# Experts 12 to 29 of a mixture-of-experts layer: one weight transfer per expert instead of two

## The chip, the cores and the metric

The kernel runs on one core of a Trainium2 chip, as one program of some 19,600 instructions. The metric is the device time of one execution in microseconds (us). Three executions of the kernel before took 1038.89, 1039.69 and 1040.97 us; the median is 1039.69 us.

## The reference, cut to what matters

Two transformer layers run on 256 tokens of width 1024, in float32. The second ends in a mixture of 32 experts: each token goes to two of them, and each expert is a gated block of hidden width 512.

```python
def hierarchical_moe(h, w_group, b_group, w_router, b_router, w_gate, w_up, w_down):
    ...
    def expert_block(args):
        e, rows_tok, rows_w = args
        xb = tok[rows_tok]
        a = xb @ w_gate[e]
        u = xb @ w_up[e]
        y = (jax.nn.silu(a) * u) @ w_down[e]
        return (y * rows_w[:, None].astype(y.dtype)).astype(tok.dtype)
    ...
x = x + hierarchical_moe(rmsnorm(x, norm2_g[i]), ...)
return rmsnorm(x, final_g)
```

The three matrices of an expert (gate and up 1024 x 512, down 512 x 1024) are 6.29 MB together, 201 MB for all 32.

## The kernel before, in words

Everything ahead of the experts takes some 610 us: the first layer, the second layer's mixer, the routing. Then the experts are taken one after the other, 0 to 31. Each works on at most 32 of its tokens (CAP); tokens beyond that go to a loop at the end, which this input leaves out.

The weights lie in memory as `w_exp[expert]`, 128 rows (one for each SBUF partition) of 3 x 4096 floats: gate, up, down. A row of gate and up together has 32 KB, one of down alone 16 KB, all three 48 KB. In SBUF the tile `sb_ring` has seven slots of 16 KB a partition. In the steady part two sets of three slots (ITEM_SLOTS, line 421: slots 4, 5, 6 and slots 0, 1, 2) take turns, so that at any time one expert is worked on while the next is being loaded. Expert 11 (SPARE_ITEM) and parts of others go to tiles that have fallen free elsewhere, and are fetched long before.

All of these transfers are asked for by the SyncE queue (SP), whose program is one list in order. For one expert of the steady part it is `load_item` (L681): wait until the gate and up products of the expert two places ahead are done (semaphore item_gu_made), ask for gate and up in one transfer (`load_pair`, L679, 4 MB); wait until the down products of that same expert are done (item_down_made), ask for down (`load_part`, L673, 2 MB). SP's waits hold up nothing but the requests that follow in its list. Experts 12 and 13 use the same function with another distance (behind=2), because expert 11 doesn't use the ring.

TensorE's part for one expert is `item` (L1596): wait for gate and up; 64 matmuls for the gate and up products (L473, "gu" below); gather the next expert's tokens (L456); turn the products and the token rows (L462, L484); scatter the previous expert's result to its tokens (L508); wait for the down weights (L1626); 32 matmuls for the down products (L493). ScalarE and VectorE copy and activate in between (L2003 to L2021, L2956 to L2964).

The last experts differ. After expert 29's `item`, TensorE makes 16 matmuls for the final norm's gains (L1682) into the same PSUM banks that the gate and up products use, and waits until ScalarE has copied them out (L1684; the two copies are L2029). Only then comes expert 30 (L1686), whose weights are fetched by `load_item` once more (L784). Expert 31's up matrix is in SBUF long before; its gate comes in three parts (L789), asked for when expert 29's gate and up products are done, and its down in two (L791). Then follow the final norm and the stores.

```python
            for k in range(2):
                load_item(k, SPARE_ITEM + 1 + k, 2)
            with sp.Fori(0, (N_EXP - SPARE_ITEM - 5) // 2) as i:
                for k in range(2):
                    load_item(k, 2 * i + SPARE_ITEM + 3 + k)
            load_item(0, LAST - 1)
```

Of the kernel before, what the change touches and what calls it, by code (L numbers as in the profile page):

```python
# [126 lines left out]
def since(stage, n):  # L127

    return PLACE.get(stage, (stage, 0))[1] + n
# [23 lines left out]
def two_layer_program(nc, dram, dump=None):  # L153
    with ExitStack() as ctx:
        sig = Signals(nc, ctx)

        def sb(name, *shape, dt=F32):
            return ctx.enter_context(nc.sbuf_tensor("sb_" + name, [P, *shape], dt))[:]
# [3 lines left out]
        ring = sb("ring", SLOTS, 4096)  # L162
# [78 lines left out]
        JOBS = [(b, kind, half) for b in range(NB) for kind in range(2) for half in range(2)]  # L241
        N_JOB = len(JOBS)
        turned = lambda q, part: sum(b + 1 for b, _, _ in JOBS[:q]) + part
        FIRST_TURN = 10
        FILL_STEPS = FIRST_TURN + 2 * N_JOB
# [175 lines left out]
        ITEM_SLOTS = ((4, 5, 6), (0, 1, 2))  # L421
        FIRST_SLOTS, SECOND_SLOTS = (3, 4, 5), (1, 0, 2)
        SPARE_ITEM = 11
# [9 lines left out]
        LAST = N_EXP - 1  # L433
# [7 lines left out]
        def gate_up_tiles(slots):  # L441

            return [[ring[:, slot, k * DE:(k + 1) * DE] for k in range(KT)] for slot in slots[0:2]]
# [129 lines left out]
        def _(sp):  # L573
            sp.dma_start(x.rearrange("p b n -> p (b n)"), dram["x"].rearrange("p b n -> p (b n)")).then_inc(sig("x_loaded"), 16)
            sp.dma_start(cols, dram["cols"]).then_inc(sig("cols_loaded"), 16)
            for n, what in enumerate(stream):
                slot, use = where[what]
# [3 lines left out]
                kind, i = what  # L581
# [87 lines left out]
            def load_part(par, expert, n, slot, signal=None):  # L669

                src = dram["w_exp"][expert].rearrange("p i n -> p (i n)")[:, n * 4096:(n + 1) * 4096] if isinstance(expert, int) \
                    else dram["w_exp"][bass.ds(expert, 1)].rearrange("e p i n -> p (e i n)")[:, n * 4096:(n + 1) * 4096]
                sp.dma_start(ring[:, slot, :], src).then_inc(sig(signal or f"item{par}_{n}_loaded"), 16)  # L673

            def load_pair(expert, slot, signal):

                item = dram["w_exp"][expert].rearrange("p i n -> p (i n)") if isinstance(expert, int) \
                    else dram["w_exp"][bass.ds(expert, 1)].rearrange("e p i n -> p (e i n)")
                sp.dma_start(ring[:, slot:slot + 2, :].rearrange("p s n -> p (s n)"), item[:, 0:8192]).then_inc(sig(signal), 16)  # L679

            def load_item(par, expert, behind=1):  # L681

                sp.wait_ge(sig("item_gu_made"), expert - behind)
                load_pair(expert, ITEM_SLOTS[par][0], f"item{par}_0_loaded")
                sp.wait_ge(sig("item_down_made"), expert - behind)
                load_part(par, expert, 2, ITEM_SLOTS[par][2])
# [90 lines left out]
            for expert in range(7, SPARE_ITEM):  # L777
                load_item(1 - expert % 2, expert)
            for k in range(2):
                load_item(k, SPARE_ITEM + 1 + k, 2)  # L780
            with sp.Fori(0, (N_EXP - SPARE_ITEM - 5) // 2) as i:
                for k in range(2):
                    load_item(k, 2 * i + SPARE_ITEM + 3 + k)
            load_item(0, LAST - 1)  # L784

            sp.wait_ge(sig("item_gu_made"), LAST - 1)
# [10 lines left out]
            with sp.If(n_over > 0):  # L797
                with sp.Fori(0, n_over) as i:
                    sp.wait_ge(sig("over_next"), i + 1)
                    expert = sp.value_load(table_i[0:1, bass.ds(i, 1)], min_val=0, max_val=N_EXP - 1)  # L800
# [26 lines left out]
        def _(pe):  # L827
# [574 lines left out]
            def project_seven(name):  # L1402

                slot, sums_slot, _, banks = MIXED[name]
                made, copied = name + "_product", name + "_copied"
                mix_weights(slot)
                w, ws = mix_quarter(slot), four_sums(sums_slot)
                main, p2, p5, p3 = (mixed_out(bank) for bank in banks)

                def product(out, left, right, start):  # L1410

                    for i in range(2):
                        for k in range(KT // 2):
                            m = pe.matmul(out[:, i, :], left[:, k, i * P:(i + 1) * P], right[:, k, :], start=start and i == 0 and k == 0,  # L1414
                                          stop=(k == KT // 2 - 1), skip_group_check=True)
                    m.then_inc(sig(made), 1)

                product(main, w[:, K_LO, 0], hT[:, K_LO, TOK[0]], True)
                product(p2, w[:, K_HI, 0], hT[:, K_HI, TOK[0]], True)
                pe.wait_ge(sig("mix_sums_ready"), since("mix_sums_ready", 1))  # L1420
                pe.wait_ge(sig(name + "_sums"), since(name + "_sums", 1))
                pe.wait_ge(sig(copied), since(copied, 1))
                product(main, ws[:, 1], mix_sums[:, 1], False)
                pe.wait_ge(sig("four_ready"), since("four_ready", NB))
                product(p5, ws[:, 0], mix_sums[:, 0], True)
                pe.wait_ge(sig(copied), since(copied, 2))
                product(main, ws[:, 2], mix_sums[:, 2], False)
                product(p3, ws[:, 3], hT[:, K_HI, TOK[1]], True)
                pe.wait_ge(sig(copied), since(copied, 3))
                product(main, w[:, K_HI, 1], mix_sums[:, 3], False)  # L1430
# [165 lines left out]
            def item(par, n, tiles, gu_loaded, down_slot, down_loaded, first=False):  # L1596

                pe.wait_ge(sig("hg_ready"), n + 1)
                for name, count in gu_loaded:
                    pe.wait_ge(sig(name), count)  # L1600
                if first:
                    for i in range(4):
                        m = item_gate_up(tiles, range(2 * i, 2 * i + 2))
                        if i < 3:
                            m.then_inc(sig("first_tiles_used"), 1)
                        else:
                            m.then_inc(sig("item_gu_made"), 1)
                else:
                    item_gate_up(tiles).then_inc(sig("item_gu_made"), 1)
                pe.wait_ge(sig("picked"), n + 2)  # L1610
                gather(1 - par).then_inc(sig("gathered"), 1)
                pe.wait_ge(sig("gu_part_ready"), n + 1)
                if not first:
                    pe.wait_ge(sig("pickT_ready"), n)
                turn_products()
                turn_picks(par).then_inc(sig("gate_up_turned"), 1)
                if not first:
                    pe.wait_ge(sig("down_out"), n)
                pe.wait_ge(sig("rows_part_ready"), n + 2)
                turn_item_rows(1 - par).then_inc(sig("item_rows_turned"), 1)  # L1620
                if not first:
                    for b in range(NB):
                        to_tokens(1 - par, n - 1, b)
                pe.wait_ge(sig("act_ready"), n + 1)
                pe.wait_ge(sig("hg_ready"), n + 2)
                pe.wait_ge(sig(down_loaded[0]), down_loaded[1])  # L1626
                (spare_down() if down_slot is None else item_down(down_slot)).then_inc(sig("item_down_made"), 1)

            def to_tokens(par, n, b):

                pe.wait_ge(sig("pickT_ready"), n + 1)
                pe.wait_ge(sig("down_out"), n + 1)
                scatter(par, b)

            def ring_item(par, slots, n, turn):

                gu_turn, down_turn = (turn, turn - 1) if slots == 0 else (turn + 1, turn + 2)
                item(par, n, gate_up_tiles(ITEM_SLOTS[slots]), [(f"item{slots}_0_loaded", 16 * gu_turn)],
                     ITEM_SLOTS[slots][2], (f"item{slots}_2_loaded", 16 * down_turn))

            def last_item(par, n):

# [34 lines left out]
            item(1, SPARE_ITEM, SPARE, [("spare_loaded", 96)], None, ("spare_down_loaded", 80))  # L1677
            with pe.Fori(0, 9) as i:
                for slots in range(2):
                    ring_item(slots, slots, 2 * i + SPARE_ITEM + 1 + slots, i + 5)  # L1680
            for k in range(KT):
                m = pe.matmul(ps[:, 2 * (1 - k // 4), (k % 4) * P:(k % 4 + 1) * P], spread(cols[:, C_FIN2 + k], 1, P), ident, start=True, stop=True)  # L1682
            m.then_inc(sig("gains_made"), 1)
            pe.wait_ge(sig("gains_read"), since("gains_read", 2))  # L1684

            ring_item(0, 0, LAST - 1, 14)  # L1686
            pe.wait_ge(sig("table_ready"), since("table_ready", 1))
            n_over = pe.value_load(table_i[0:1, 16:17], min_val=0, max_val=16)
            last_item(1, N_EXP - 1)
# [19 lines left out]
        def _(act):  # L1709
# [229 lines left out]
            def main_copies(name):  # L1939

                _, _, first, banks = MIXED[name]
                made, copied = name + "_product", name + "_copied"
                for after, (half, b) in ((1, (0, 0)), (3, (0, 1)), (5, (1, 1))):
                    act.wait_ge(sig(made), since(made, after))
                    act.activation(mixed_home(first, half, b), mixed_out(banks[0]), ACT.Copy).then_inc(sig(copied), 1)
# [1245 lines left out]
```

## Time and profile before

| what | value |
|---|---|
| median of three executions | 1039.69 us |
| the profiled execution's own time | 1039.11 us |
| its span, first to last instruction | 1037.3 us |
| TensorE busy | 913.6 us (88% of the span) |
| VectorE, ScalarE busy | 508.6 us, 238.2 us |
| hardware DMA queue (q1) | 24368 packets, 287.69 MB, 67.9% of 16 engines' span |

The profile is of one execution on the chip. All times in it are counted from the first instruction, so its rows end at 1037.3; the 1.8 us up to the execution's own time lie around the span. A busy TensorE in it is not TensorE at full speed: it has a granted clock of its own, given per stretch.

### The profile page before, as it was taken

The page shows a single profiled execution, that of the slowest core. Times are in us where ns is not written, and L with a number is a line of the kernel's source. Part 1 is how long each engine was busy: PE and PEld are TensorE (multiplying, and loading weights), DVE is VectorE, ACT ScalarE, POOL GpSimd, SP SyncE. Part 2 cuts the span into 40 slices and gives each one's busy share as a digit, 9 for nine tenths or more (in the row PEclk, how much of TensorE's full clock was granted, in tenths as well). Part 3 has the DMA queues.
Part 4 walks back from the last instruction along what each step waited for, and adds up shares of the span by engine and source line. Part 5 has one row for each costly group of instructions (what it writes and reads, how often), then busy time and mean ns, then how long its engine had stood idle before and what let it go on. Part 6 is the DMA issues. An engine that isn't in the chain of part 4 may idle for free.

```text
span 1037.3 us, 19561 instructions
## 1 busy us (share of the span) xinstructions
PE 913.6 (88%) x8288; PEld 612.6 (59%) x8288; DVE 508.6 (49%) x1276; ACT 238.2 (23%) x499; POOL 4.7 (0%) x11
## 2 busy tenths in 40 slices
PE   9999999999999999999999998677867767686776
PEld 7986467864489999644696455333533433343344
DVE  4894546678785555567668474221322212221222
ACT  2015223461221111000412042221222112211223
POOL 0100000000000000000000000000000000000000
PEclk9999999999999999999999999988998888888899
DMA  9744330035244444653256999999999999999995
GB/s 366 273 177 177 131 115 2 2 157 203 104 182 163 162 163 170 281 206 134 82 203 285 361 354 436 424 428 435 428 429 425 437 432 428 428 433 433 428 425 226
DMA packets 24426, 288.54 MB, mean 278 GB/s; under 512 B 2864, under 2 KB 4656, under 8 KB 9904
## 3 DMA queue, kind: packets, MB, share of 16 engines
q1 hardware_dynamic: 24368, 287.69, 67.9%
q8 instruction: 46, 0.75, 0.3%
q14 instruction: 12, 0.10, 0.0%
HBM read 286.63 MB, written 1.05 MB: 277 GB/s over the span
## 4 chain that ended last, share of the span: by engine, by line
PE 47%; DMA 27%; DVE 5%; issue 1%; ACT 1%; ACTq 0%; SPq 0%; DVEq 0%
DMA sb_ring<-w_exp 27%; PE ps L1317 12%; PE ps L473 8%; PE ps L1355 6%; PE ps L1414 2%; PE ps L1233 2%; PE ps L1473 2%; PE ps L1303 1%; PE ps L1393 1%; PE ps L1192 1%; PE ps L1185 1%; PE ps L493 1%; PE ps L1439 1%; PE ps L831 1%; PE ps L1099 1%
## 5 line engine op out<-in xcount | busy, mean ns | idle before, releaser
L473 PE MATMUL ps<-sb_ring,sb_own 128*32 128x256 f32 x1920 | 150.8, 473 | 102.0 <-DMA sb_ring<-w_exp 100.7
L473 PEld LDWEIGHTS ps<-sb_ring,sb_own 128*32 128x32 f32 x1920 | 75.2, 135 | 174.2 <-DMA sb_ring<-w_exp 108.6
L2960 DVE TENSOR_TENSOR sb_own<-sb_own,ps 128x128 f32<-128x128 f32 x32 | 9.2, 288 | 303.2 <-ACT sb_own L2003 303.2
L1317 PE MATMUL ps<-sb_nsa,sb_ring 128*128 128x128 f32 x640 | 74.7, 275 | 0.0
L1317 PEld LDWEIGHTS ps<-sb_nsa,sb_ring 128*128 128x128 f32 x640 | 73.1, 192 | 0.0
L493 PE MATMUL ps<-sb_ring,sb_own 128*32 128x256 f32 (+1 forms) x1024 | 60.1, 375 | 3.8 <-DVE sb_own L2960 2.7
L2014 ACT ACTIVATE sb_own<-ps 128x256 f32<-128x256 f32 x32 | 12.3, 385 | 197.7 <-PE ps L473 197.7
L1317 PE MATMUL ps<-sb_hT,sb_ring 128*128 128x128 f32 x480 | 56.9, 275 | 0.0
L1317 PEld LDWEIGHTS ps<-sb_hT,sb_ring 128*128 128x128 f32 x480 | 55.3, 192 | 0.1
L849 PE MATMUL ps<-sb_ring,sb_hT 128*128 128x512 f32 (+1 forms) x128 | 50.6, 549 | 0.0
L493 PEld LDWEIGHTS ps<-sb_ring,sb_own 128*32 128x32 f32 x1024 | 31.5, 109 | 29.4 <-issue 12.1
L1355 PE MATMUL ps<-sb_ring,sb_raw 128*128 128x512 f32 x86 | 42.0, 592 | 0.0
L2010 ACT ACT_TABLE_LOAD x30 | 38.5, 1283 | 0.5
L849 PEld LDWEIGHTS ps<-sb_ring,sb_hT 128*128 128x128 f32 x128 | 23.8, 190 | 24.1 <-issue 22.4
L456 PE MATMUL ps<-sb_merge,sb_own 128*32 128x256 f32 x512 | 34.9, 380 | 2.2 <-issue 1.0
L508 PE MATMUL ps<-sb_own 32*128 32x256 f32 (+1 forms) x528 | 36.7, 393 | 0.0
L2021 ACT ACTIVATE sb_own<-ps 128x256 f32<-128x256 f32 x31 | 11.9, 384 | 100.9 <-PE ps L493 97.8
L1912 ACT ACTIVATE sb_raw<-ps 128x256 f32<-128x256 f32 x30 | 11.6, 385 | 87.5 <-PE ps L1317 87.5
L1355 PEld LDWEIGHTS ps<-sb_ring,sb_raw 128*128 128x128 f32 x86 | 16.3, 190 | 20.6 <-issue 20.6
L462 PE MATMUL ps<-sb_cols,sb_own 128*128 128x128 f32 x128 | 27.2, 294 | 0.8 <-ACT sb_own L2014 0.5
L508 PEld LDWEIGHTS ps<-sb_own 32*128 32x128 f32 x528 | 23.4, 184 | 6.1 <-issue 5.4
L456 PEld LDWEIGHTS ps<-sb_merge,sb_own 128*32 128x32 f32 x512 | 16.6, 110 | 14.7 <-issue 2.0
(615 smaller groups left out, 1491.7 us busy)
## 6 DMA issues: line engine op xcount, KB each, us to landing
sb_ring<-w_exp SPq DMA_DIRECT2D x26, 4096.0 KB, 23.6
sb_ring<-w_exp SPq DMA_DIRECT2D x33, 2048.0 KB, 22.8
sb_ring<-w_in SPq DMA_DIRECT2D x13, 2048.0 KB, 8.8
sb_ring<-w_gu SPq DMA_DIRECT2D x11, 2048.0 KB, 8.8
sb_ring<-w_dn SPq DMA_DIRECT2D x10, 1024.0 KB, 6.9
sb_ring<-w_out SPq DMA_DIRECT2D x4, 2048.0 KB, 8.2
sb_ring<-w_exp SPq DMA_DIRECT2D x7, 1024.0 KB, 10.9
sb_ring<-w_exp SPq DMA_DIRECT2D x10, 512.0 KB, 7.6
```

The lines of the kernel that those rows point to most:

```text
L456: m = pe.matmul(ps[group(j), 0, 0:256], pick[par][:, b, :], xn[:, b, j * 256:(j + 1) * 256], start=(b == 0), stop=(b == NB - 1))
L462: m = pe.transpose(ps[:, bank, c * P:(c + 1) * P], part[:, c * P:(c + 1) * P], ident)
L473: m = pe.matmul(ps[group(j), 2, 0:256], hgT[:, k, :], w[j // 2][k][:, (j % 2) * 256:(j % 2 + 1) * 256], start=(k == 0), stop=(k == KT - 1))
L493: m = pe.matmul(out[group(q), pieces, :], actT[:, f, :], w[:, pieces, f, q, :], start=(f == 0), stop=(f == 3))
L508: m = pe.matmul(acc[:, q, b, at], pickT[par][group(q), b, :], down_part[group(q), at], start=False, stop=stop, skip_group_check=True)
L849: m = pe.matmul(ps[:, (n + 2) % 4, 0:width], hT[:, k, b * P:(b + 1) * P], w[:, k, 0:width], start=(k == 0), stop=(k == KT - 1))
L1233: m = pe.matmul(ps[:, bank, :], left[:, k, :], right[:, k, :], start=start and k == 0, stop=(k == KT // 2 - 1), skip_group_check=True)
L1317: m = pe.matmul(out[:, i, :], w[:, k, i * P:(i + 1) * P], h[:, k, :], start=start and i == 0 and k == 0, stop=(k == KT // 2 - 1), skip_gro ...
L1355: m = pe.matmul(ps[:, SUM_BANK[j], :], *terms[j], start=(n == 0), stop=(n == N_FC - 1), skip_group_check=True)
L1414: m = pe.matmul(out[:, i, :], left[:, k, i * P:(i + 1) * P], right[:, k, :], start=start and i == 0 and k == 0, stop=(k == KT // 2 - 1), s ...
L1473: m = pe.matmul(ps[:, 4 + 2 * b + half, :], src[:, k % NHT, b * P:(b + 1) * P], w[:, k, :], start=first and k == tiles[0], stop=last and k ...
L2010: act.activation(stat[:, 15:16], cols[:, C_EPS:C_EPS + 1], ACT.Silu)
```

## The change

Experts 12 to 29 (eighteen) are fetched by a new function, `load_whole`: one transfer of 6 MB in rows of 48 KB, into the three slots of the set at once, with one semaphore. It is asked for after both waits, when the gate and up products and the down products of the expert two places ahead are done. TensorE then waits for the whole expert before its gate and up products, and no longer before its down products. Expert 30 is still fetched in two transfers, and expert 31 in its five parts.

```diff
+            def load_whole(par, expert, behind=1):
+
+                item = dram["w_exp"][expert].rearrange("p i n -> p (i n)") if isinstance(expert, int) \
+                    else dram["w_exp"][bass.ds(expert, 1)].rearrange("e p i n -> p (e i n)")
+                slot = ITEM_SLOTS[par][0]
+                sp.wait_ge(sig("item_gu_made"), expert - behind)
+                sp.wait_ge(sig("item_down_made"), expert - behind)
+                sp.dma_start(ring[:, slot:slot + 3, :].rearrange("p s n -> p (s n)"), item).then_inc(sig(f"item{par}_0_loaded"), 16)
...
             for k in range(2):
-                load_item(k, SPARE_ITEM + 1 + k, 2)
+                load_whole(k, SPARE_ITEM + 1 + k, 2)
             with sp.Fori(0, (N_EXP - SPARE_ITEM - 5) // 2) as i:
                 for k in range(2):
-                    load_item(k, 2 * i + SPARE_ITEM + 3 + k)
+                    load_whole(k, 2 * i + SPARE_ITEM + 3 + k)
             load_item(0, LAST - 1)
...
-                pe.wait_ge(sig(down_loaded[0]), down_loaded[1])
+                if down_loaded:
+                    pe.wait_ge(sig(down_loaded[0]), down_loaded[1])
...
-            def ring_item(par, slots, n, turn):
+            def ring_item(par, slots, n, turn, whole=False):
...
-                     ITEM_SLOTS[slots][2], (f"item{slots}_2_loaded", 16 * down_turn))
+                     ITEM_SLOTS[slots][2], None if whole else (f"item{slots}_2_loaded", 16 * down_turn))
...
-                    ring_item(slots, slots, 2 * i + SPARE_ITEM + 1 + slots, i + 5)
+                    ring_item(slots, slots, 2 * i + SPARE_ITEM + 1 + slots, i + 5, whole=True)
...
-            ring_item(0, 0, LAST - 1, 14)
+            item(0, LAST - 1, gate_up_tiles(ITEM_SLOTS[0]), [("item0_0_loaded", 16 * 14)], ITEM_SLOTS[0][2], ("item0_2_loaded", 16 * 4))
```

## Rows read from the trace of the kernel before

**Rows 1.** The page: DMA busy in 40 slices, and the chain by engine and line.

```profile
DMA  9744330035244444653256999999999999999995
GB/s 366 273 177 177 131 115 2 2 157 203 104 182 163 162 163 170 281 206 134 82 203 285 361 354 436 424 428 435 428 429 425 437 432 428 428 433 433 428 425 226
...
PE 47%; DMA 27%; DVE 5%; issue 1%; ACT 1%; ACTq 0%; SPq 0%; DVEq 0%
```

**Rows 2.** Chain in order of time, 806 to 1026: start, us, what.

```profile
806.07 6.19 PE ps L473 x64
...
840.70 23.77 DMA sb_ring<-w_exp
864.46 0.04 issue
864.51 5.39 PE ps L473 x64
...
986.83 23.78 DMA sb_ring<-w_exp
1010.61 0.14 issue
1010.74 3.66 PE ps L473 x64
...
1019.20 3.50 PE ps L473 x64
...
1025.04 1.88 PE ps L493 x64
```

**Rows 3.** Timeline, TensorE and SP, one steady expert: start, us, engine, line, idle before.

```profile
864.51 5.35 PE L473 MATMUL ps<-sb_ring,sb_own 128*32 128x256 f32 x64 [3.27 <-DMA sb_ring<-w_exp]
...
870.07 0.33 SPq L679 DMA_DIRECT2D sb_ring<-w_exp  x1
...
872.85 1.93 PE L493 MATMUL ps<-sb_ring,sb_own 128*32 128x256 f32 x32
874.98 0.33 SPq L673 DMA_DIRECT2D sb_ring<-w_exp  x1
```

**Rows 4.** Request for expert 29's down, and its landing; the last request and its landing.

```profile
L673 SPq DMA_DIRECT2D sb_ring<-w_exp x1: 333/333/333, 977.3 to 977.3; - x1
...
DMA to landing us min/median/max: 23.6/23.6/23.6
...
L791 SPq DMA_DIRECT2D sb_ring<-w_exp x2: 432/436/439, 1002.5 to 1002.9; - x2
...
DMA to landing us min/median/max: 18.6/20.6/22.5
```

**Rows 5.** DMA issues from 760 to 980: times, KB each, median us to landing.

```profile
sb_ring<-w_exp SPq DMA_DIRECT2D x15, 4096.0 KB, 23.6
sb_ring<-w_exp SPq DMA_DIRECT2D x15, 2048.0 KB, 23.6
```

**Rows 6.** One transfer into an idle queue at 524.6, and one at 601.6.

```profile
L673 SPq DMA_DIRECT2D sb_ring<-w_exp x1: 328/328/328, 524.6 to 524.6; - x1
...
DMA to landing us min/median/max: 7.3/7.3/7.3
...
sb_hT<-w_exp SPq DMA_DIRECT2D x1, 1024.0 KB, 5.9
```

**Rows 7.** Timeline of TensorE alone: the longest gu after expert 13, and its down.

```profile
952.19 6.46 PE L473 MATMUL ps<-sb_ring,sb_own 128*32 128x256 f32 x64 [4.44 <-DMA sb_ring<-w_exp]
961.63 1.93 PE L493 MATMUL ps<-sb_ring,sb_own 128*32 128x256 f32 x32
```

**Rows 8.** Timeline at expert 10: requests for expert 12, wait for expert 10.

```profile
728.28 0.33 SPq L673 DMA_DIRECT2D sb_ring<-w_exp  x1
731.60 5.35 PE L473 MATMUL ps<-sb_ring,sb_own 128*32 128x256 f32 x64 [3.37 <-DMA sb_ring<-w_exp]
```

**Rows 9.** Timeline of the tail: experts 29 and 30, all engines.

```profile
996.02 5.04 PE L473 MATMUL ps<-sb_ring,sb_own 128*32 128x256 f32 x64 [4.34 <-DMA sb_ring<-w_exp]
...
1001.13 1.28 SPq L789 DMA_DIRECT2D sb_ring<-w_exp  x3
...
1005.92 2.05 PE L1682 MATMUL ps<-sb_cols 128*128 128x128 f32 x16
...
1008.01 1.08 ACT L2029 ACTIVATE sb_nsa<-ps 128x512 f32<-128x512 f32 x2 [1.57 <-PE ps L1682]
...
1010.74 3.66 PE L473 MATMUL ps<-sb_ring,sb_own 128*32 128x256 f32 x64 [2.77 <-DMA sb_ring<-w_exp]
```

**Rows 10.** Windows 1006 to 1010.7: us, busy by engine, TensorE clock, DMA share, GB/s.

```profile
1006.00:1008.00 2.00, 1.97 (x16) 1.78 (x16) 0.19 (x2) 0.39 (x1) 0.00 (x0) 1.00 0.96 410
1008.00:1010.70 2.70, 0.00 (x0) 0.00 (x0) 0.00 (x0) 1.18 (x3) 0.00 (x0) 1.00 0.93 394
```

## The prediction

> **What bounds the kernel now.** I read the page first: from slice 25 (about 620 us) to the end the DMA row is all nines and the rate stays at 424 to 437 GB/s [rows 1]. So the expert stage runs at the pace of its weights. The chain of waits in order of time shows the same: a transfer of some 23 us, a gu that could start only when it landed, then the next transfer, because its request waited for that gu [rows 2]. Each expert costs the time of its bytes: gu of expert 16 starts at 806.07 and that of expert 30 at 1010.74, fourteen experts later, or 14.62 us each; 6.29 MB in 14.62 us is 430 GB/s, the rate of the whole stage.
>
> TensorE is not the bound there. In the timeline of one expert, gu starts at 864.51, 0.05 after the landing at 864.46; down ends and its request goes out at 874.98; the remaining 4 us TensorE waits [rows 2, 3]. That changes at 1010.74: from expert 30's gu on, the chain is TensorE's and ScalarE's work with no transfer in it [rows 2]. So two questions decide: does the stream of weights get faster or slower, and when can expert 30's gu start?
>
> **The change, part by part.**
>
> *Two requests become one, 18 times.* SP spends 0.33 us less per expert; SP idles between requests, so nothing. What a transfer's boundary costs in a full queue is bounded by equal bytes in unequal numbers of transfers. One expert, two transfers: 14.62 us (above). From expert 30's gate and up (landed at 1010.61) to the last landing (1002.9 + 22.5 = 1025.4) [rows 2, 4] also 6.29 MB land: down of 30, three gate parts and two down parts of 31, in six transfers of 2, 1, 0.5, 0.5, 1 and 1 MB, in 14.79 us. Four more boundaries cost 0.17 us: 0.04 us each. Those parts have shorter rows, so this holds shorter rows in it as well. A second reading: down is asked for 4.91 us after its pair (870.07, 874.98) [rows 3] and the two have the same time to landing, 23.6 us [rows 5], so down takes 4.91 of the 14.62; two thirds of the bytes take 9.71; 2 x 4.91 - 9.71 = 0.11 us a transfer. That is a small difference of large numbers, each rounded to 0.1, so I take 0.04. Eighteen boundaries: **-0.7 us**, with -0.3 and -2.1 as ends.
>
> The Trainium skill ("DMA: Bandwidth & Descriptors", Anatomy of one DMA) gives each DMA a fixed cost of about 2.0 us beside bytes / 436e3; paid in full, 18 of them would be 36 us. The trace disagrees for a queue that never empties: the six transfers above would by that have taken 8 us more than two, and took 0.17.
>
> *The request comes later.* The pair was asked for 5.6 us after the landing of the expert two places ahead (870.07 against 864.46), the whole only when down is done, 10.5 us after it (874.98) [rows 2, 3]. At that moment the other set's expert is still in flight for 14.62 - 10.5 = 4.1 us more. A 2 MB transfer into an idle queue lands after 7.3 us against 4.9 in the full one: 2.4 us of start and end [rows 6]. Margin 1.7 us, so the stream doesn't run dry: **0**. In the slowest case gu takes 6.46, the down ends at 961.63 + 1.93 = 963.56, 11.4 after the landing [rows 7]; with the SP's 0.2 the margin is 0.6. It is thin; see the rivals. At the beginning it is wider: the request for expert 12 goes out at 728.28, when before only its down did, and expert 10's gate and up land only at 731.60, with its down still behind them [rows 8]. Expert 12 then lands about 0.9 us after TensorE could start it; the stream doesn't notice.
>
> *The use comes later.* gu now waits for the down weights too, 4.9 us later than before. For experts 12 to 28 this costs nothing: TensorE's 10.5 us still fit in 14.62, and what it does per expert is the same. TensorE's wait before the down (L1626) goes away, worth nothing: the down weights had landed long before.
>
> *The end is where the later use is exposed.* Before, expert 29's gu starts at 996.02; the gains' matmuls run at 1005.92 for 2.05 us, ScalarE's two copies at 1008.01 for 1.08, ending at 1009.09; expert 30's pair lands at 1010.61, so the gains cost nothing, with 1.5 us to spare [rows 2, 9]. After, expert 29 is whole only when its down lands, at 977.3 + 23.6 = 1000.9 [rows 4]. From its landing to the end of the copies it was 1009.09 - 995.98 = 13.1 us (gu starts 0.04 after a landing) with a gu of 5.04; a typical gu takes 5.35 [rows 3, 9], so 13.4. Expert 30's gu could then start at 1000.9 + 13.4 + 0.1 = 1014.4 instead of 1010.74: +3.6 us. Its pair, asked for after expert 28's gu, is there at 1010.6 as before, so from here TensorE is late, not the DMA. gu 30 itself took 3.66 after an idle of 2.77, while a gu right behind other work takes 3.50 [rows 2, 9]: the idle falls to 1.1 and 0.2 us is gained. The granted clock was 1.00 (2.4 GHz) on both sides of the gap [rows 10], so no drop of the clock is expected. Sum of this step **+3.4 us**; with gu at 5.0 or 6.46 (expert 29's phase against the clock is open) +3.1 or +4.5.
>
> *After that* everything moves along with gu 30. Expert 31's gate parts are asked for 4.9 us later (1001.13 before), behind expert 30's transfers, which fill the queue until about 1015.5; they land as before, and the work that wants them is 3.4 us later. So they hold nothing up.
>
> **Sum**: 3.4 - 0.7 = +2.7 us. The profiled execution would go from 1039.11 (span 1037.3) to 1041.8; its time stands 0.6 under the median, so the median goes from 1039.69 to **1042.4 us**. Bounds: 3.1 - 2.1 = +1.0 and 4.5 - 0.3 = +4.2, 1040.7 to 1043.9.
>
> **The rivals.**
>
> *1. The stream gains what the end loses (not slower).* The mechanism: a boundary, or a shorter row, costs more than 0.04 us. At 0.11 (the second reading) the sum is 3.4 - 2.1 = +1.3, 1041.0, within 0.2%. It breaks even at 3.4 / 18 = 0.19 us a boundary, and is faster by 0.2% from 0.31. For it: down's share of 4.91. Against it: six transfers for the bytes of two cost only 0.17 us more. Chance 0.22, of it 0.04 for more than 0.31.
>
> The skill's rule of 2.0 us per DMA would make it 1039.7 + 3.4 - 36, about 1007 us. By the same comparison of equal bytes I give it 0.01, inside the 0.04.
>
> *2. The stream runs dry between experts (slower still).* If start and end of a transfer take 3.5 us and not 2.4 (1 MB at 601.6 took 5.9, of which its bytes are 2.4) [rows 6], the common margin of 1.7 falls to 0.6 and that of a slow gu to -0.5. A gu over 6.1 us comes four times in sixteen experts, first at 806.07, last at 952.19 [rows 2, 7]: 4 x 0.5 = 2 us, 1044.5 us. It decides from 4.1 us on, where every expert would pay. For it: the margin is thin. Against: 2.4 holds for a transfer of this very kind into the ring. Chance 0.13.
>
> *3. The later use is not exposed*, because expert 29's landing moves ahead or the work before gu 30 overlaps otherwise: then only -0.7 is left, 1039.0. Against it: gains, copies and gu 30 are in one order through one PSUM bank. Chance 0.06.
>
> **How the numbers follow.** Forecast 0.59 (1040.7 to 1043.9, of which about a seventh lies within 0.2% of before), rival 1 0.22, rival 2 0.13, rival 3 0.06. 0.2%, 2.1 us, is about what a measurement of this kernel can tell from no change. Slower by more: 0.50 of the forecast and 0.12 of rival 2, 0.62; within: 0.09, 0.18 of rival 1, 0.01 of rival 2 and 0.04 of rival 3, 0.32; faster: 0.04 of rival 1 and 0.02 of rival 3, 0.06. The predicted time is the forecast's. The range reaches down to 1040.2, through most of rival 1, and up to 1045.0, through rival 2's first case.
>
> **What would show it.** Right: 18 w_exp transfers of 6144 KB; steady landings still 14.6 us apart, or up to 0.1 less; DMA share near 1.00 up to 1015; expert 29's gu at about 1000 to 1001; no DMA wait before expert 30's gu, but ScalarE's L2029 copies ending just ahead of it, at about 1013 to 1014. Wrong: landings 14.5 us apart or less (rival 1), landings over 14.7 apart with dips of the DMA share once per expert (rival 2), or a DMA wait still ahead of gu 30 (rival 3).

## The result, and the profile after

The changed kernel took 1046.04 us (median of five executions, 1044.61 to 1047.14) against 1039.69 us: a ratio of 1.0063 (95% interval 1.0052 to 1.0074). It is slower, as forecast, but by 6.4 us and not by 2.7; the time lies above the range. The profiled execution took 1046.31 us, span 1044.5, so 7.2 us more than the profiled one of before.

The page of the changed kernel: its head, the rate in 40 slices, and the chain by engine and line.

```profile
span 1044.5 us, 19511 instructions
...
GB/s 366 272 177 172 142 101 2 2 176 207 99 159 162 171 173 178 290 197 135 47 262 235 411 355 434 429 430 427 433 434 416 403 419 420 420 429 422 422 427 198
...
PE 51%; DMA 24%; DVE 5%; issue 1%; ACT 1%; SPq 0%; ACTq 0%; DVEq 0%
```

Against [rows 1]: the expert stage no longer holds 424 to 437 GB/s. From slice 31 (about 780 us) on it has slices of 403, 416, 419 and 420. The stretch from 760 to 980, in the windows view (us, busy time of TensorE, its weight load, VectorE, ScalarE and GpSimd with instructions, granted clock, DMA share, GB/s), before and then after:

```profile
760.00:980.00 220.00, 154.54 (x2010) 80.64 (x2010) 48.40 (x240) 44.32 (x92) 0.00 (x0) 0.85 1.01 431
```

```profile
760.00:980.00 220.00, 148.29 (x1944) 79.02 (x1948) 45.31 (x226) 42.53 (x87) 0.00 (x0) 0.84 0.99 419
```

The rate falls by 2.8% where a gain was expected. The list of DMA issues of the same stretch has one kind of transfer in place of the two of [rows 5], 19.0 us from its request to its landing instead of 23.6, so with that much less in the queue ahead of it:

```profile
sb_ring<-w_exp SPq DMA_DIRECT2D x15, 6144.0 KB, 19.0
```

TensorE's timeline for experts 14 to 19 (start, us, instruction, idle before and what ended it) shows when each expert had landed, since every gu starts some 0.05 us after that:

```profile
781.66 6.18 PE L473 MATMUL ps<-sb_ring,sb_own 128*32 128x256 f32 x64 [4.78 <-DMA sb_ring<-w_exp]
...
796.17 5.35 PE L473 MATMUL ps<-sb_ring,sb_own 128*32 128x256 f32 x64 [3.50 <-DMA sb_ring<-w_exp]
...
811.73 6.50 PE L473 MATMUL ps<-sb_ring,sb_own 128*32 128x256 f32 x64 [5.38 <-DMA sb_ring<-w_exp]
...
826.40 3.66 PE L473 MATMUL ps<-sb_ring,sb_own 128*32 128x256 f32 x64 [3.33 <-DMA sb_ring<-w_exp]
...
842.08 5.00 PE L473 MATMUL ps<-sb_ring,sb_own 128*32 128x256 f32 x64 [7.19 <-DMA sb_ring<-w_exp]
...
856.61 6.25 PE L473 MATMUL ps<-sb_ring,sb_own 128*32 128x256 f32 x64 [4.70 <-DMA sb_ring<-w_exp]
```

Read the differences of the starts: 14.51, 15.56, 14.67, 15.68, 14.53. Most are 14.5, a little under the 14.6 of before; some are a whole microsecond longer. Now read which: the gu at 781.66 is long (6.18), and the expert that was asked for behind it starts 15.56 after its forerunner; the gu at 811.73 is long (6.50), and the expert asked for behind it comes 15.68 after. The SP queue's timeline has these two requests:

```profile
792.92 0.34 SPq L688 DMA_DIRECT2D sb_ring<-w_exp  x1
...
823.32 0.33 SPq L688 DMA_DIRECT2D sb_ring<-w_exp  x1
```

They go out 3.2 us ahead of the landing at 796.13 and 3.0 us ahead of that at 826.35, so only that much of the expert in flight is left. It isn't always too little, as three later gus show:

```profile
887.39 6.22 PE L473 MATMUL ps<-sb_ring,sb_own 128*32 128x256 f32 x64 [5.37 <-DMA sb_ring<-w_exp]
901.92 5.35 PE L473 MATMUL ps<-sb_ring,sb_own 128*32 128x256 f32 x64 [3.48 <-DMA sb_ring<-w_exp]
916.46 5.35 PE L473 MATMUL ps<-sb_ring,sb_own 128*32 128x256 f32 x64 [4.35 <-DMA sb_ring<-w_exp]
```

Behind the gu of 6.22 the request also goes out 3.2 us ahead of the landing, at 898.68, and its expert starts 14.54 after its forerunner: nothing is lost. The gu of 5.00 at 842.08, on the other hand, was followed by a loss of 0.70 us (the landing at 871.80).

The chain of waits in order of time, from the request for expert 29 on (start, us, what), shows the other loss:

```profile
985.16 19.33 DMA sb_ring<-w_exp
...
1004.54 5.35 PE ps L473 x64
...
1012.83 1.89 PE ps L493 x32
...
1014.71 2.00 PE ps L1692 x16
...
1016.73 1.09 ACT sb_nsa L2039 x2
...
1017.87 3.66 PE ps L473 x64
```

Where [rows 2] had a transfer right ahead of expert 30's gu, now expert 29, the gains and ScalarE's copies stand there. The 7.2 us of span are made up so:

| stretch | before | after | difference |
|---|---|---|---|
| up to the landing of expert 10's gate and up, ahead of the changed transfers | 731.56 | 731.87 | +0.3 |
| from there until expert 29 is complete | 269.33 | 272.62 | +3.3 |
| from there to expert 30's gu | 9.85 | 13.38 | +3.5 |
| from expert 30's gu to the end | 26.5 | 26.6 | +0.1 |

In the second line the changed transfers of experts 14 to 29 lose 4.8 us in gaps above 14.54, and 18 boundaries fewer give back about 1.5.

### The profile page after: what moved, and what is told of

Same layout as the page of the kernel before. It is cut to its first block, busy times and chain, and to the rows that moved or that the text cites. A ratio compares the mean times of both kernels' runs of the same rounds, so it can differ in the third digit from the quotient of the medians.

```text
span 1044.5 us, 19511 instructions
## 1 busy us (share of the span) xinstructions
PE 915.9 (88%) x8288; PEld 614.1 (59%) x8288; DVE 508.9 (49%) x1276; ACT 238.0 (23%) x499; POOL 4.7 (0%) x11
## 4 chain that ended last, share of the span: by engine, by line
PE 51%; DMA 24%; DVE 5%; issue 1%; ACT 1%; SPq 0%; ACTq 0%; DVEq 0%
DMA sb_ring<-w_exp 24%; PE ps L1326 12%; PE ps L473 8%; PE ps L1364 6%; PE ps L493 3%; PE ps L1423 2%; PE ps L1242 2%; PE ps L1482 2%; PE ps L508 2%; PE ps L456 1%; PE ps L1312 1%; PE ps L1402 1%; PE ps L1201 1%; PE ps L1194 1%; PE ps L462 1%; PE ps L1448 1%
## 5 line engine op out<-in xcount | busy, mean ns | idle before, releaser
L473 PE MATMUL ps<-sb_ring,sb_own 128*32 128x256 f32 x1920 | 153.0, 479 | 108.1 <-DMA sb_ring<-w_exp 105.7
L462 PEld LDWEIGHTS ps<-sb_cols,sb_own 128*128 128x128 f32 x128 | 12.9, 141 | 20.6 <-issue 12.4
```

What stands on the lines that cost most here:

```text
L462: m = pe.transpose(ps[:, bank, c * P:(c + 1) * P], part[:, c * P:(c + 1) * P], ident)
L473: m = pe.matmul(ps[group(j), 2, 0:256], hgT[:, k, :], w[j // 2][k][:, (j % 2) * 256:(j % 2 + 1) * 256], start=(k == 0), stop=(k == KT - 1))
```

## The experiments

The theory to test after this: the exposed end costs 3.4 us, as forecast; the rest is the late request, by which the stream loses time, most of it behind long gus. The rivals: rows of 48 KB are slower in themselves; or the whole loss is the later use.

**The late request and the later use apart.** The first kernel keeps the two transfers and their requests as before, and lets TensorE wait for the down weights too before gu, for experts 12 to 29. The second asks for both transfers late as well.

```diff
-            def ring_item(par, slots, n, turn):
+            def ring_item(par, slots, n, turn, both=False):
...
+                     [(f"item{slots}_0_loaded", 16 * gu_turn)] + ([(f"item{slots}_2_loaded", 16 * down_turn)] if both else []),
```

```diff
+            def load_late(par, expert, behind=1):
+
+                sp.wait_ge(sig("item_gu_made"), expert - behind)
+                sp.wait_ge(sig("item_down_made"), expert - behind)
+                load_pair(expert, ITEM_SLOTS[par][0], f"item{par}_0_loaded")
+                load_part(par, expert, 2, ITEM_SLOTS[par][2])
...
-                load_item(k, SPARE_ITEM + 1 + k, 2)
+                load_late(k, SPARE_ITEM + 1 + k, 2)
```

> The kernel before with one difference: for experts 12 to 29 TensorE waits for the down weights as well before gate and up; requests and transfers stay as they were (two per expert, asked for early). Theory (the change's loss has two parts: the later use exposed at the end, some 3.5 us, and a stream that runs dry engine by engine because of the late request): here only the first part is left, 1039.7 + 3.5 = 1043.2 us, expert 30's gate and up at about 1014.3 on the trace instead of 1010.7, landings still 14.61 us apart. Rival A (the long rows or the large transfer are slow in themselves, the end costs 3.5): the same 1043.2, as no long row is left; it is told apart by the next run. Rival B (the whole loss is the stream's): no change, 1039.7.

> The kernel before with two transfers per expert in their old rows (32 KB and 16 KB), but both asked for only when the whole expert two places ahead is done, and TensorE waits for both before gate and up: the timing of the change without its transfer. Theory (dry engines): the same stream loss as the change and none of the gain of fewer transfers, 1047 to 1048.5 us, landings irregular, some 15 to 15.7 us apart. Rival A (long rows slow in themselves): the stream stays at 14.61 per expert and only the end is left, 1043.2.

The later use alone took 1042.62 us (1041.02 to 1043.5) against 1039.19 us on that chip: a ratio of 1.003 (1.002 to 1.004), or +3.4 us. Its landings stay 14.61 apart. TensorE's timeline at its end shows the exposed work:

```profile
1001.58 3.66 PE L473 MATMUL ps<-sb_ring,sb_own 128*32 128x256 f32 x64 [3.26 <-DMA sb_ring<-w_exp]
...
1009.98 2.05 PE L1683 MATMUL ps<-sb_cols 128*128 128x128 f32 x16
...
1013.21 3.66 PE L473 MATMUL ps<-sb_ring,sb_own 128*32 128x256 f32 x64 [1.18 <-ACT sb_nsa L2030]
```

ScalarE's copies, and no transfer, now release expert 30's gu, at 1013.21 after a short gu of expert 29 (3.66), and at 1017.87 after one of 5.35 above.

With the late request added it took 1048.94 us (1045.51 to 1049.01), a ratio of 1.009 (1.0076 to 1.0103): 6.3 us more than with the later use alone, although its rows are the 32 KB and 16 KB of before. So long rows are not the cause. Its windows row from 760 to 980:

```profile
760.00:980.00 220.00, 150.96 (x1937) 77.91 (x1936) 45.70 (x228) 42.64 (x87) 0.00 (x0) 0.84 1.00 423
```

**The late request without the later use**: load_late alone, TensorE as before.

> The kernel before with two transfers per expert, both asked for only when the whole expert two places ahead is done; TensorE starts gate and up as soon as these have landed, as before. The late request alone. Theory: the engines run dry only when late request and late use come together; here the queue still holds 4.9 + 14.6 - 10.5 = 9 us of work at the request: no change, 1039.2 to 1039.7, landings 14.61 us apart. Rival (asking late costs by itself, some 0.2 us an expert): 1042 or more.

1039.77 us (1038.82 to 1041.5), a ratio of 1.0005 (0.9996 to 1.0013): nothing. Here TensorE starts an expert when its pair lands, some 5 us ahead of the rest, and is done with it 5 us earlier against the stream; the request is late in the program's order and not in time. Its DMA issues from 760 to 980:

```profile
sb_ring<-w_exp SPq DMA_DIRECT2D x15, 4096.0 KB, 18.6
sb_ring<-w_exp SPq DMA_DIRECT2D x15, 2048.0 KB, 23.0
```

The down lands 23.0 us after its request, close to the 23.6 of [rows 5]; the whole expert of the change lands after 19.0. So it takes both halves, the wait for all bytes and the request behind the down, to empty the queue.

**The exposed end taken away**: the change with expert 29 in two transfers again, asked for and used as before.

```diff
-            with sp.Fori(0, (N_EXP - SPARE_ITEM - 5) // 2) as i:
+            with sp.Fori(0, (N_EXP - SPARE_ITEM - 5) // 2 - 1) as i:
...
+            load_whole(0, LAST - 3)
+            load_item(1, LAST - 2)
...
-            with pe.Fori(0, 9) as i:
+            with pe.Fori(0, 8) as i:
...
+            ring_item(0, 0, LAST - 3, 13, whole=True)
+            item(1, LAST - 2, gate_up_tiles(ITEM_SLOTS[1]), [("item1_0_loaded", 16 * 14)], ITEM_SLOTS[1][2], ("item1_2_loaded", 16 * 7))
```

> The changed kernel, but expert 29 comes in two transfers again (gate and up at once, down later), so that TensorE starts it 4.9 us earlier; 12 to 28 stay whole. Theory: the exposed end goes, expert 30's gate and up wait for their transfer again, and only the stream's loss is left: 1046.0 - 3.6 = 1042.4 us. Rival B (the whole loss is the stream's): no change against the changed kernel, 1046.0.

A miss: 1047.95 us (1041.65 to 1048.68), a ratio of 1.008 (1.0066 to 1.0094). Only the profiled execution, 1041.65, came near what was expected. So I ran it again on another chip, beside the changed kernel itself.

> The changed kernel itself, beside the others on the same chip, since e3_split29 was slower than it in all but its profiled execution (1041.65 there, 1047 to 1048.7 in five others). If the loss by dry engines is a matter of luck (how the slow gates and ups fall), the changed kernel spreads as widely here: between 1043 and 1050 us. If not, it is 1044.6 to 1047.1 again, and e3_split29 has a loss of its own.

> e3_split29 once more, for another profile and more executions. Theory (dry engines, with luck): two groups of times again or a wide spread, from 1041 to 1049, and the profile's landings account for its time whichever it is: the sum of the gaps over 14.54 us is its loss. Rival (a loss of its own in the end, where experts 28 and 29 were taken out of the loop): the slow executions show the loss behind expert 28's landing.

The changed kernel took 1048.92 us there (1046.16 to 1049.76; before 1039.53; ratio 1.0087, 1.0074 to 1.01), the one with expert 29 split 1045.88 (1042.97 to 1047.62; 1.0057, 1.0044 to 1.0069). So on one chip the split saves 3 us. Between its two measurements, on different chips, the median of the same kernel moved by 2.9 us (change) and 2.1 us (split), and single executions of the split kernel lie up to 7.0 us apart. The two profiled executions of this one kernel, 1041.65 and 1047.18, can be compared stretch by stretch: from expert 13's landing to expert 28's it is 219.0 us in the first and 225.3 in the second (15 x 14.54 = 218.1 would be without loss, 219.3 it was before). This 6.3 us is the 5.5 between them and more; the other stretches differ by +0.5 and -1.3. TensorE's timeline of the slower one around its largest losses:

```profile
872.12 6.54 PE L473 MATMUL ps<-sb_ring,sb_own 128*32 128x256 f32 x64 [5.43 <-DMA sb_ring<-w_exp]
...
886.64 3.66 PE L473 MATMUL ps<-sb_ring,sb_own 128*32 128x256 f32 x64 [3.14 <-DMA sb_ring<-w_exp]
...
903.41 6.26 PE L473 MATMUL ps<-sb_ring,sb_own 128*32 128x256 f32 x64 [8.28 <-DMA sb_ring<-w_exp]
```

After a gu of 6.54 the expert asked for behind it (at 883.75, 2.8 us ahead of the landing) is used 16.77 us after its forerunner: 2.2 us lost in one step. The gu of 6.26 is followed by a gap of 16.25 in the same way.

What the prediction took for one queue is 16 DMA engines. An expert has 128 rows, and the records of the 48 KB rows have a median of 1.82 us; 8 rows on each engine make the 14.53. A transfer raises its semaphore 16 times, once for each, and the trace has these events. In before the last engine ends 3.5 us after the first, at every landing from 805 us on. In the change, landing, distance to the one ahead, and first to last of the 16, from expert 13 on:

```
767.07           3.44      842.03  +15.68  2.38      916.41  +14.53  1.24
781.61  +14.54   3.47      856.56  +14.53  2.40      931.25  +14.84  1.40
796.13  +14.52   2.59      871.80  +15.24  2.45      945.79  +14.54  1.36
811.69  +15.56   2.25      887.35  +15.55  2.39      960.34  +14.55  0.90
826.35  +14.66   2.29      901.88  +14.53  2.09      974.94  +14.60  0.98
                                                 989.96  +15.01  0.96
```

An engine that ends well ahead of the last has nothing to do until the next request's rows come. The packet records show it: between 0.75 and 1.0 us after the request at 823.32 only 5 of the 16 engines were moving a row. The first rows after such a gap took 2.0 to 3.7 us. Over the stage the distance fell from 3.5 to 1.0 us, because early engines waited; not with each loss, though: at the landing of 842.03, 1.14 us late, it had grown from 2.29 to 2.38.

Sorted by what was left of the expert in flight at the request, over the profiles of the change (both) and the split (both): with 2.8 to 3.9 us left (gu over 6 us, 20 times) the next landing lost 0.69 us on average (-0.01 to 2.23); with 3.9 to 5.8 (gu of 5 to 6, 34 times) 0.12. Seven of the 20 lost under 0.1. The distance of the engines doesn't tell which: the three largest losses (2.23, 1.76 and 1.71) came with the engines 2.1, 1.0 and 2.6 us apart, while in the change the landing behind 781.61, with 3.47 of distance and 4.5 left, lost nothing. Nor were engines idle at every loss: in the second profile of the split kernel the landing behind 856.47 lost 1.07 us with 15 or 16 engines busy. If the late request is the cause, a shorter gu must take the loss away.

**A shorter gu**: the split kernel, with six matmuls of no use to the result (keep_clock, L1579) after each of experts 12 to 28, in the time in which TensorE waits for the weights.

```diff
                     ring_item(slots, slots, 2 * i + SPARE_ITEM + 1 + slots, i + 5, whole=True)
+                    keep_clock(6)
             ring_item(0, 0, LAST - 3, 13, whole=True)
+            keep_clock(6)
```

> As e3_split29, and behind each of the experts 12 to 28 TensorE makes six matmuls whose result nobody uses, some 0.7 us each, in the time in which it waited for weights. They keep the granted clock at its full level, so that gate and up take 3.5 us instead of 5 to 6.5 and the next request goes out 1.5 to 3 us earlier. Theory (dry engines): the margin is back, the stream loses nothing and keeps the gain of fewer transfers (0.07 us an expert), landings 14.54 us apart: 1038.5 to 1039.2 us. Rival A (long rows slow in themselves): the stream is as before, 1042.4, as e3_split29.

1038.07 us (1037.53 to 1038.98), a ratio of 0.9986 (0.9977 to 0.9995): 10 us under the split kernel of the same chip, and 1.1 under before. TensorE's timeline, and the windows row from 760 to 980:

```profile
970.94 3.66 PE L473 MATMUL ps<-sb_ring,sb_own 128*32 128x256 f32 x64 [1.52 <-DMA sb_ring<-w_exp]
...
979.36 4.59 PE L1583 MATMUL ps<-sb_cols 128*128 128x429 f32 x12
...
985.56 3.66 PE L473 MATMUL ps<-sb_ring,sb_own 128*32 128x256 f32 x64 [1.61 <-DMA sb_ring<-w_exp]
...
1010.32 3.66 PE L473 MATMUL ps<-sb_ring,sb_own 128*32 128x256 f32 x64 [1.37 <-DMA sb_ring<-w_exp]
```

```profile
760.00:980.00 220.00, 197.57 (x2200) 108.11 (x2193) 49.03 (x245) 44.18 (x92) 0.00 (x0) 0.99 1.00 432
```

The granted clock is 0.99, against 0.84 above; gu takes 3.66; from 796 us on the request goes out with 5.8 us left, 15 or 16 engines are busy behind it, and from 782 to 971 us the landings stand 14.52 to 14.55 apart. (Six matmuls of this kind make 12 records.) The same with expert 29 whole as in the change:

> As e4_split29_warm (six unused matmuls behind each of the experts 12 to 28), but expert 29 is whole again as in the change. The stream has its margin, so only the exposed end is added to e4_split29_warm's 1038.07: expert 29 lands some 4.9 us later, of which a fast gate and up (3.5) and the idle time leave expert 30's start 1.3 us later. Theory: 1039.4 us (1038.9 to 1040.0). Rival (the end costs nothing): 1038.0.

1039.47 us (1038.82 to 1040.95), a ratio of 0.9999 (0.9991 to 1.0008). So with a fast gu the whole change, its exposed end included, is neither gain nor loss against the kernel before; by the two ratios the end costs 1.4 us here. TensorE's timeline there:

```profile
1000.13 3.66 PE L473 MATMUL ps<-sb_ring,sb_own 128*32 128x256 f32 x64 [1.54 <-DMA sb_ring<-w_exp]
...
1011.78 3.66 PE L473 MATMUL ps<-sb_ring,sb_own 128*32 128x256 f32 x64 [1.18 <-ACT sb_nsa L2043]
```

**The dummies alone**, in the kernel before, to see whether they make the gain by themselves.

> The kernel before with the six unused matmuls behind each of the experts 12 to 28 and nothing else: what the full clock is worth without whole transfers. Theory: nothing, since the kernel before waits for its weights and has 9 us of requests in the queue: 1039.2 to 1039.8, landings 14.61 us apart; e4_split29_warm's gain is then that of fewer transfers alone (17 x 0.07 = 1.2 us). Rival (the clock at the end, or the earlier requests, gave the gain): 1038.0 to 1038.4, as e4_split29_warm.

1041.06 us (1040.25 to 1042.41), a ratio of 1.0016 (1.0007 to 1.0025): slower, so the gain of the warm split kernel isn't the dummies' own. But no change was expected, and that is a miss. TensorE's timeline at the end, and then the windows of TensorE alone there (us, busy time, granted clock, DMA share, GB/s):

```profile
996.74 3.66 PE L473 MATMUL ps<-sb_ring,sb_own 128*32 128x256 f32 x64 [1.89 <-DMA sb_ring<-w_exp]
...
1005.13 2.05 PE L1686 MATMUL ps<-sb_cols 128*128 128x128 f32 x16
...
1011.34 5.35 PE L473 MATMUL ps<-sb_ring,sb_own 128*32 128x256 f32 x64 [4.16 <-DMA sb_ring<-w_exp]
```

```profile
1007.18:1011.34 4.16, 0.00 (x1) 1.00 0.97 414
1011.34:1013.20 1.86, 1.86 (x24) 0.69 0.95 401
1013.20:1016.70 3.50, 3.50 (x49) 0.68 0.99 405
```

Expert 29 and the gains are done earlier, so TensorE stands still for 4.16 us ahead of expert 30's gu instead of the 2.77 of [rows 9]. The granted clock, 1.00 before, is 0.69 in that gu, between the two levels of 1.2 and 2.4 GHz, and it takes 5.35 us instead of 3.66: 1.7 us on a path that has only TensorE's work left.

**A still later request**: the change, with SP waiting until the down products have also been copied out of PSUM (about 0.55 us more).

```diff
-                sp.wait_ge(sig("item_down_made"), expert - behind)
+                sp.wait_ge(sig("down_out"), expert - behind)
```

> The changed kernel with its request half a microsecond later still: SP waits until ScalarE has copied the down products out (some 0.55 us after they are done), in place of the down products themselves. A dose of lateness alone. In four profiles of kernels with whole transfers an expert requested with 3.0 to 3.5 us left before the landing of the one in flight lost 0.69 us on average, with 4.1 to 5.2 left 0.12, with 5.8 or more nothing. Theory: the common margin of 4.2 to 4.5 falls to 3.7 to 3.9 and the slow ones' to 2.7, so each of 16 experts loses some 0.3 to 0.6 us more: 5 to 9 us over the changed kernel on the same chip, 1052 to 1058. Rival (the loss is set by something else in the whole transfers, not by the margin): 1046 to 1049, as the changed kernel.

1049.92 us (1048.26 to 1050.26; before 1039.7; 1.0099, 1.0084 to 1.0115). The size missed: it is 3.9 us over the change's first measurement and only 1.0 over its second, on other chips, so the times alone don't show that it is slower than the change. The streams do: from expert 13's landing to expert 28's it is 226.7 us, against 222.9 and 222.8 in the two profiles of the change, and the four gus over 6 us in that stretch (2.7 to 3.4 us left) lost 1.31 us on average. So the direction is right. A loss gives the next expert that much more time in flight, so the losses can't add up expert for expert; that is my reading, not a measurement.

**The price of an empty queue by itself**: the change, with SP asking for an expert only when the one ahead of it has landed.

```diff
                 for k in range(2):
+                    sp.wait_ge(sig(f"item{1 - k}_0_loaded"), 16 * (i + 6))
```

> The changed kernel with one more wait on SP: experts 14 to 29 are asked for only when the expert before them has landed, so that the queue is always empty at the request. This prices the start into an empty queue by itself: the gaps between landings, less the 14.5 us that an expert's bytes take in a full queue. By the prediction's price (2.4 us, from a 2 MB transfer) the gaps are 16.9 to 17.0 us and the time is some 1046 + 16 x 2.4 less the loss already there, 1078 to 1082. Theory now (requests with 3.0 to 3.5 us left still lost 0.69 us on average, those with 4.1 to 5.2 left 0.12): the price is 3.5 to 4.5 us, the gaps are 18.0 to 19.0 us and the time is 1095 to 1110.

One execution took 1091.79 us (before 1038.88). Its DMA issues from 800 to 1020, and TensorE's timeline:

```profile
sb_ring<-w_exp SPq DMA_DIRECT2D x13, 6144.0 KB, 17.3
```

```profile
821.22 5.93 PE L473 MATMUL ps<-sb_ring,sb_own 128*32 128x256 f32 x64 [8.75 <-DMA sb_ring<-w_exp]
...
838.69 5.73 PE L473 MATMUL ps<-sb_ring,sb_own 128*32 128x256 f32 x64 [6.71 <-DMA sb_ring<-w_exp]
...
856.11 5.56 PE L473 MATMUL ps<-sb_ring,sb_own 128*32 128x256 f32 x64 [6.85 <-DMA sb_ring<-w_exp]
```

The gus start 17.4 us apart, 17.63 on average over the stage. An expert lands 17.3 us after its request: 17.3 - 14.5 = 2.8 us for start and end. My theory of the moment wanted 3.5 to 4.5, and missed; the prediction's 2.4 was nearer. So the price alone would fit into the 2.8 to 3.9 us that the worst requests had left, and 13 of those 20 lost time all the same. The price is measured to the last engine's end; with the engines apart, the early ones pay while the last still works, and at some requests the last ones are slower too. From 770 to 980 us 70 of 1792 records of rows in the change took over a quarter longer than the median, in the warm split kernel 8 of 1847; at the landing of 903.36 of the split kernel (its second profile) 14 engines had ended by 901.4 and two came 1.8 us later, about one row. Why the last engines are held up at some late requests and not at others stays open.

## Why the prediction was right or wrong

- **The end: right.** +3.4 us was forecast, and the kernel with the later use alone shows +3.4 us in time; the row from expert 29's landing to expert 30's gu grew by 3.5 in the change. The path is the one named: gu 29, down, gains, ScalarE's copies, gu 30, with no transfer ahead of it. It rests on gu 29, which took the 5.35 that was assumed; with the fast gu of the warm kernels the end costs 1.4. Only the 0.2 us at gu 30 wasn't there: it took 3.66 again. The 3.50 of [rows 2] is a piece of the chain, which starts where the piece ahead of it ends; on TensorE's timeline that gu (expert 31's) runs from 1019.02 to 1022.66, or 3.64.
- **Fewer boundaries: right in kind, the size between its two readings.** An undisturbed expert lands 14.53 us after the one ahead instead of 14.61: 0.08 us a boundary, where 0.04 was taken and 0.11 stood beside it. Eighteen give about 1.5 us. That is rival 1's gain, and the stream did win it between the losses; the warm split kernel shows it left over, 1.1 us under before.
- **The later request: here it failed**, in the step "Margin 1.7 us, so the stream doesn't run dry: **0**." It cost 4.8 us in the profiled execution. What the requests had left was foreseen well (4.1 in common and some 3.0 behind a slow gu; measured 3.9 to 5.8 and 2.8 to 3.9), and the 2.4 was not far off (the empty queue measured 2.8). Wrong was the step that sets the one against the other, as if nothing were lost while what is left exceeds the price. The requests behind slow gus had that much left, and they lost 0.69 us on average and up to 2.23; in the kernels with a fast gu, with 5.8 left, nothing was lost. The queue has 16 ends, and engines stood idle or took longer over their rows although the last one was still at work. The event records of the trace of before have the engines 3.5 us apart; I didn't read them. That distance alone doesn't foretell the losses, and what sets the size of each stays open.
- **Rival 2 was right in kind**: the stream loses time at late requests. Its mark "landings over 14.7 apart" fits, since six landings are 14.8 to 15.7 apart; "dips of the DMA share once per expert" doesn't, since only six of 16 experts paid, though the rate is 419 instead of 431 GB/s. Its condition, 3.5 us of start and end, isn't what was measured (2.8), and its 1044.5, the forecast and 2 us, was too low: it counted four slow gus at 0.5 us each, while the six losses were 0.30 to 1.14, and only three of them came behind a gu over 6.1.
- **Rival 3 fell.** Expert 29's landing moved back with the stream, not ahead.
- **SP's time: nothing** was costed; no run tests it by itself.
- **After gu 30 everything moves along: right**, 26.5 us before and 26.6 after.

In the sum: +3.4 - 0.7 + 0 was forecast; +3.5 (end), -1.5 (boundaries), +4.8 (late requests), +0.3 (ahead of the change) and +0.1 (behind gu 30) were measured in the profiled executions. What stays open is which gu comes long in which execution, and so how much the stream loses in one: the second measurement of the same kernel, on another chip, was 2.9 us slower.

## What to carry to other kernels

A request may come late only with clearly more in flight than the price of a start into an empty queue: here that price was 2.8 us, requests with 2.8 to 3.9 us left still lost 0.69 us on average, and only those with 5.8 left, in the warm kernels, lost nothing. Read the first and the last of a transfer's semaphore events before calling a margin sufficient, and the longest case of the work ahead of the request, not the usual one. Joining transfers moves both ends, the request to the latest of the old ones and the use to the latest landing; price both, also at the last use of the loop, where nothing hides it. Where a margin hangs on TensorE's clock, dummy work in its waits can buy the margin (1038.07 us, faster than both kernels), but look at what idles longer afterwards.

## What the runs showed of the hardware

- In the kernel before the 16 DMA engines stayed apart, 3.5 us from 805 to 1010 us. In the change, where some ran empty at late requests, the distance fell to 1.0 us. It fell without that too, but less: from 3.6 to 2.5 us in the warm kernel with expert 29 whole. In the trace of before it had grown by 1.1 us at the landing of 762, behind a fetch of 16 KB of instructions at 760.6 that took 1.07 us. That the fetch did it isn't shown: behind those at 744.8 and 752.5 the distance stayed at 2.1.
- A transfer of 6.29 MB lands 17.3 us after its request into an empty queue, and 14.53 us after the one ahead of it in a full one; a boundary between two transfers in a full queue costs 0.08 us. The Trainium skill ("DMA: Bandwidth & Descriptors", Anatomy of one DMA) has about 2.0 us a DMA beside bytes / 436e3, fitted to transfers issued from GpSimd, while these are issued from SyncE. By it the estimate is 16.4 us here; the empty queue took 0.9 us more than that, and the full one next to none of the fixed part.
- Expert 30's gu took 5.35 us behind a stillness of 4.16 and 4.28 us and, in the split kernel's second profile, of 2.89 (granted clock 0.68 to 0.69 in all three), and 3.66 behind one of 2.77 or less (1.00 in before). TensorE's timelines of the split kernel's two profiles:

```profile
1012.09 5.35 PE L473 MATMUL ps<-sb_ring,sb_own 128*32 128x256 f32 x64 [4.28 <-DMA sb_ring<-w_exp]
```

```profile
1017.59 5.35 PE L473 MATMUL ps<-sb_ring,sb_own 128*32 128x256 f32 x64 [2.89 <-DMA sb_ring<-w_exp]
```

The length of the stillness doesn't decide alone: in the steady stage a gu took 3.66 behind one of 3.33 us (826.40 in the change).
